# Eight-core GLA and sliding-window decoder step: weights stored by the host in the order of their loads

**Profile.** One profiled execution on the slowest core, in us unless ns is written; L12 is line 12 of the kernel. 1 busy time (PEld: TensorE's weight loads), 2 busy tenths in 40 slices (PEclk: granted clock), 3 DMA queues, 4 the chain that ended last, 5 costly groups with the idle time before them and its releaser, 6 DMA issues.

```text
span 1250.8 us, 23569 instructions; the slowest of 8 cores (1243.0 to 1250.8 us)
## 1 busy us (share of the span) xinstructions
PE 1203.6 (96%) x8450; PEld 648.5 (52%) x8450; DVE 579.6 (46%) x975; ACT 561.5 (45%) x1147; POOL 97.3 (8%) x132
## 2 busy tenths in 40 slices
PE   2899999999999999999999999999999999999995
PEld 2466674544554455445544454556655555554442
DVE  3467441136324612551356555622256555666237
ACT  4576434165416532661563333421237474766222
POOL 0100110001000100010001211100000000000001
PEclk9899999999999999999999999999999999999998
DMA  8897791444544773294529988627534345444758
GB/s 203 213 177 172 155 125 68 68 68 122 98 68 68 185 116 54 67 186 68 85 88 225 209 190 169 141 39 137 85 52 71 60 69 96 68 89 114 156 130 305
DMA packets 110808, 151.89 MB, mean 121 GB/s; under 512 B 5480, under 2 KB 84904, under 8 KB 108472
## 3 DMA queue, kind: packets, MB, share of 16 engines
q0 software_dynamic: 84048, 88.65, 43.4%
q1 hardware_dynamic: 26360, 61.60, 15.9%
q10 hardware_dynamic: 288, 0.14, 0.0%
HBM read 193.58 MB, written 29.10 MB: 178 GB/s over the span
## 4 chain that ended last, share of the span: by engine, by line
PE 91%; DMA 4%; ACT 1%; issue 1%; DVE 1%; DVEq 0%; SPq 0%; POOL 0%; ACTq 0%; POOLq 0%
PE ps L347 30%; PE ps L737 17%; PE ps L522 10%; PE ps L681 7%; PE ps L417 3%; PE ps L441 3%; DMA sb_wbuf<-w_in_a 2%; DMA arena<-xw 2%; PE ps L348 2%; PE ps L360 2%; PE ps L701 2%; PE ps L453 2%; PE ps L777 2%; PE ps L750 1%; PE ps L539 1%; PE ps L545 1%
## 5 line engine op out<-in xcount | busy, mean ns | idle before, releaser
L1188 DVE TENSOR_TENSOR arena<-ps,arena 128x512 f32<-128x512 f32 (+8 forms) x344 | 194.3, 569 | 439.8 <-PE ps L523 151.2
L347 PE MATMUL ps<-sb_wbuf,arena 128*128 128x512 bf16 (+1 forms) x1710 | 388.1, 379 | 0.0
L832 ACT ACTIVATE arena<-arena 128x512 bf16<-128x512 f32 (+8 forms) x363 | 265.0, 750 | 271.9 <-DVE arena L1188 204.8
L832 ACT ACTIVATE arena<-ps 128x512 bf16<-128x512 f32 (+8 forms) x343 | 176.6, 552 | 326.1 <-PE ps L348 101.5
L347 PEld LDWEIGHTS ps<-sb_wbuf,arena 128*128 128x128 bf16 (+1 forms) x1710 | 163.3, 98 | 196.1 <-issue 7.4
L737 PE MATMUL ps<-arena,sb_wbuf 128*128 128x384 bf16 (+1 forms) x1440 | 231.7, 314 | 0.0
L737 PEld LDWEIGHTS ps<-arena,sb_wbuf 128*128 128x128 bf16 x1440 | 139.0, 98 | 84.0 <-issue 13.6
L522 PE MATMUL ps<-arena,sb_wbuf 128*128 128x384 bf16 (+1 forms) x720 | 128.1, 330 | 0.0
L1188 DVE TENSOR_TENSOR arena<-ps,sb_gvec 128x512 bf16<-128x512 bf16 (+4 forms) x142 | 104.6, 776 | 35.5 <-PE ps L361 22.7
L1188 DVE TENSOR_TENSOR arena<-arena 128x1024 bf16<-128x1024 bf16 (+3 forms) x120 | 72.8, 613 | 58.6 <-ACT arena L832 54.3
L681 PE MATMUL ps<-sb_wbuf,arena 128*128 128x512 bf16 x432 | 99.1, 379 | 0.2 <-DVE arena L1188 0.2
(11 more groups left out here) (117 smaller groups left out, 835.5 us busy)
## 6 DMA issues: line engine op xcount, KB each, us to landing
sb_wbuf<-w_in_a POOLq DMA_DIRECT2D x24, 1024.0 KB, 14.8
arena<-xw SPq DMA_DIRECT2D x16, 1024.0 KB, 9.9
sb_wbuf<-w_in_b POOLq DMA_DIRECT2D x16, 1024.0 KB, 13.8
sb_wbuf<-w_in_a POOLq DMA_DIRECT2D x20, 512.0 KB, 16.7
arena<-xw SPq DMA_DIRECT2D x36, 256.0 KB, 7.0
arena<-st_in SPq DMA_DIRECT2D x16, 512.0 KB, 13.0
ssamp<-arena SPq DMA_DIRECT2D x16, 512.0 KB, 3.4
sb_wbuf<-w_out_a POOLq DMA_DIRECT2D x8, 1024.0 KB, 16.9
```

Of the source, the lines that this page charges most:

```text
L347: e.matmul(psum[b][:T, 0:nco], lhsT=xTt[:, k, c0:c0 + T], rhs=wt[:, k, wc:wc + nco], start=k == 0, stop=False)
L832: return e.activation(out=out, in_=in_, func=func, **kw)
L1188: return e.tensor_tensor(out=out, in0=in0, in1=in1, op=op)
```

**Timings so far.**

| | us |
|---|---|
| median of 3 runs | 1253.46 |
| lowest, highest | 1253.16, 1254.41 |
| time of the profiled execution | 1252.36 |
| its span, slowest core | 1250.8 |
| spans of its 8 cores | 1243.0 to 1250.8 |
| TensorE (PE) busy on that core | 1203.6 (96%) |
| VectorE, ScalarE, GpSimd busy | 579.6, 561.5, 97.3 |
| GpSimd's DMA queue (weights, h1s, y): 84048 packets, 88.65 MB | 43.4% of 16 engines' span |
| SyncE's DMA queue (rows, states): 26360 packets, 61.60 MB | 15.9% |

**Computes.**

```python
def gla_layer(h, s0, g_norm, w_in, w_gate_up, b_gate, g_onorm, w_out):
    xn = rmsnorm(h, g_norm)
    proj = xn @ w_in                              # [2048, 6160]: q 1024, k 1024, v 2048, r 2048, glow 16
    q, k, v, r, glow = jnp.split(proj, [...], axis=-1)
    ...
    o, S = gla_chunked(q, k, v, logg, s0)         # 4 heads, keys of 256, values of 512
    o = rmsnorm(o, g_onorm.reshape(GLA_HEADS, GLA_DV))
    o = o.reshape(B, L, GLA_VALUE_DIM).astype(h.dtype) * jax.nn.silu(r)
    return h + o @ w_out, S.astype(s0.dtype)      # [2048, 2048]

def trunk(...):
    h, S = gla_layer(...)
    kv = rmsnorm(h, g_norm_kv) @ w_kv             # [2048, 512]
    q, z = jnp.split(rmsnorm(h, g_norm_b) @ w_in_b, 2, axis=-1)   # [2048, 4096]
    o = sink_attention(q, k, v, qpos, kpos, sinks)
    h = h + (o * jax.nn.silu(z)) @ w_out_b        # [2048, 2048]
    return rmsnorm(h, g_final), S, k, v
```

**Patch.** The host stores each block of 2048 x 512 as [128 partitions, 16 row groups, 512 columns], in one piece, so that the part of a block that goes to one partition is contiguous: a load of 8 row groups reads one run of 16 KB in each partition, a quarter of a block (4 row groups) one of 8 KB; before, each was made of runs of 2 KB, and of 1 KB for q and k. Q and k of a head now lie side by side in one block, and come in two loads in place of four. The k columns of the pre-stage, two heads side by side, are stored once more as blocks of their own. Buffers, order of the loads, waits and all arithmetic stay as they are.

```diff
--- before.py
+++ after.py
@@ -117,8 +117,8 @@
     xw = din("xw", [2048, D]); xs = din("xs", [32, D])
     st_in = din("st_in", [4, 4, 256, 512])
     ck = din("ck", [4, 128, 256]); cv = din("cv", [4, 128, 256])
-    w_in_a = din("w_in_a", [D, 6160]); w_out_a = din("w_out_a", [D, D])
-    w_kv = din("w_kv", [D, 512]); w_in_b = din("w_in_b", [D, 4096]); w_out_b = din("w_out_b", [D, D])
+    w_in_a = din("w_in_a", [14, 128, 16, 512]); w_out_a = din("w_out_a", [4, 128, 16, 512])
+    w_kv = din("w_kv", [1, 128, 16, 512]); w_in_b = din("w_in_b", [8, 128, 16, 512]); w_out_b = din("w_out_b", [4, 128, 16, 512])
     wglow_d = din("wglow", [128, 16, 16]); wgu_d = din("wgu", [16, 1024])
     bgT_d = din("bgT", [128, 8]); gonT_d = din("gonT", [128, 16]); maskc_d = din("maskc", [128, 1184], BF16)
     gvec_d = din("gvec", [128, 3, 16]); gfin_d = din("gfin_bc", [128, D])
@@ -282,17 +282,17 @@
 
         WL = []
         for h in range(4):
-            WL.append((("v", h), [(w_in_a[:, 2048 + 512 * h:2048 + 512 * (h + 1)], 0)], ("pv", h, 9)))
-            WL.append((("qk", h), [(w_in_a[:, 256 * h:256 * (h + 1)], 0), (w_in_a[:, 1024 + 256 * h:1024 + 256 * (h + 1)], 256)], ("qk", h, 2, 3)))
-            WL.append((("r", h), [(w_in_a[:, 4096 + 512 * h:4096 + 512 * (h + 1)], 0)], ("r", h, 9)))
+            WL.append((("v", h), w_in_a[h], ("pv", h, 9)))
+            WL.append((("qk", h), w_in_a[4 + h], ("qk", h, 2, 3)))
+            WL.append((("r", h), w_in_a[8 + h], ("r", h, 9)))
         for blk in range(4):
-            WL.append((("oa", blk), [(w_out_a[:, 512 * blk:512 * (blk + 1)], 0)], ("oa", blk, 9)))
-        WL.append((("kv",), [(w_kv, 0)], ("kvp", 9)))
+            WL.append((("oa", blk), w_out_a[blk], ("oa", blk, 9)))
+        WL.append((("kv",), w_kv[0], ("kvp", 9)))
         for g in range(4):
-            WL.append((("z", g), [(w_in_b[:, 2048 + 512 * g:2048 + 512 * (g + 1)], 0)], ("zu", g, 2, 3)))
-            WL.append((("q", g), [(w_in_b[:, 512 * g:512 * (g + 1)], 0)], ("qu", g, 2, 3)))
+            WL.append((("z", g), w_in_b[4 + g], ("zu", g, 2, 3)))
+            WL.append((("q", g), w_in_b[g], ("qu", g, 2, 3)))
         for blk in range(4):
-            WL.append((("ob", blk), [(w_out_b[:, 512 * blk:512 * (blk + 1)], 0)], ("ob", blk, 8)))
+            WL.append((("ob", blk), w_out_b[blk], ("ob", blk, 8)))
         WN = {name: n for n, (name, _, _) in enumerate(WL)}
 
         def wtile(*name):
@@ -1620,21 +1620,16 @@
         def gpsimd(e):
             def wload(name):
                 n = WN[name]
-                _, parts, _ = WL[n]
+                _, src, _ = WL[n]
                 wb = wbuf[n % 2]
                 e.wait_ge(*at(*(WL[n - 2][2] if n >= 2 else ("ps", 2, 1) if n else ("pkt", 3, 1, 1))))
-                for ap, off in parts:
-                    nco = ap.shape[1]
-                    src = ap.rearrange("(k p) n -> p k n", p=128)
-                    for kh in range(2):
-                        last = kh == 1 and off == parts[-1][1]
-                        e.dma_start(out=wb[:, kh * 8:(kh + 1) * 8, off:off + nco], in_=src[:, kh * 8:(kh + 1) * 8, :]).then_inc(
-                            *dma(f"w{n % 2}", *name, *(() if last else (off, kh))))
+                for kh in range(2):
+                    e.dma_start(out=wb[:, kh * 8:(kh + 1) * 8, :], in_=src[:, kh * 8:(kh + 1) * 8, :]).then_inc(
+                        *dma(f"w{n % 2}", *name, *(() if kh else (kh,))))
 
 
             def kload(pair):
-                h0 = (2, 0)[pair]
-                src = w_in_a[:, 1024 + 256 * h0:1536 + 256 * h0].rearrange("(k p) n -> p k n", p=128)
+                src = w_in_a[12 + pair]
                 for q in range(4 if pair == 0 else 2):
                     nk = 4 if pair == 0 else 8
                     if pair == 0 and q == 2:
@@ -1642,7 +1637,7 @@
                     e.dma_start(out=wbuf[0][:, q * nk:(q + 1) * nk, :], in_=src[:, q * nk:(q + 1) * nk, :]).then_inc(*dma(f"wk{q}", "k", pair))
 
             def vload(h):
-                src = w_in_a[:, 2048 + 512 * HP[h]:2560 + 512 * HP[h]].rearrange("(k p) n -> p k n", p=128)
+                src = w_in_a[HP[h]]
                 for kh in range(2):
                     e.dma_start(out=wbuf[1][:, kh * 8:(kh + 1) * 8, :], in_=src[:, kh * 8:(kh + 1) * 8, :]).then_inc(
                         *dma("w1", *(("vp", h) if kh else ("first", h))))
@@ -1863,8 +1858,12 @@
     pk = lambda v: np.ascontiguousarray(f(v).reshape(16, 128).T)
     gvec = np.ascontiguousarray(np.stack([pk(g_norm_a), pk(g_norm_kv), pk(g_norm_b)], axis=1))
     bc = lambda v, n: np.ascontiguousarray(np.broadcast_to(f(v).reshape(1, n), (128, n)))
+    blocks = lambda w: np.ascontiguousarray(w.reshape(16, 128, -1, 512).transpose(2, 1, 0, 3))
+    kq = [w_in_a[:, 1024 * s:1024 * s + 1024].reshape(2048, 4, 256) for s in range(2)]
+    w_in_l = np.concatenate([blocks(w_in_a[:, 2048:4096]), blocks(np.stack(kq, axis=2).reshape(2048, 2048)),
+                             blocks(w_in_a[:, 4096:6144]), blocks(w_in_a[:, 1024:2048])[::-1]], axis=0)
     shared = dict(
-        w_in_a=w_in_a, w_out_a=w_out_a, w_kv=w_kv, w_in_b=w_in_b, w_out_b=w_out_b,
+        w_in_a=w_in_l, w_out_a=blocks(w_out_a), w_kv=blocks(w_kv), w_in_b=blocks(w_in_b), w_out_b=blocks(w_out_b),
         wglow=np.ascontiguousarray(w_in_a[:, 6144:6160].reshape(16, 128, 16).transpose(1, 0, 2)),
         wgu=f(w_gate_up)[0], gvec=gvec, gonT=pk(g_onorm_a), maskc=c["maskc"],
         bgT=np.ascontiguousarray(f(b_gate).reshape(8, 128).T),
```

**Effect.** About level: a run takes 0.49% more time than it did.

The changed kernel takes 1259.89 us (median of 12 runs) against 1254.44 us before: it is slower by 0.49%, ratio 1.0049, 95% interval 1.0033 to 1.0066. The profiled execution took 1260.37 us; its slowest core is core 4 with 1258.8 us, the others have 1246.2 to 1254.7 us. Executions in which the cores of one die, or of both, ran slower at a lower granted clock are left out of all times and ratios.

A forecast was written before the change was run, and what follows sets the result against it. TensorE was taken to bound the kernel. At the start, 3.0 (first k quarter) + 0.5 (better packed transfers) + 0.5 (second k load) = about 4 us, less some 0.5 for later row-tile waits, gave 1250.0 us, range 1245.5 to 1254.5.

The forecast's parts named there:

- the strongest way to the slower side: Row tiles 4 to 6 and following land later behind larger weight pieces, giving about 1257 us; chance of slower 0.11.
- the loads are no limit of TensorE behind the start: After the start: TensorE busy 1203.6 of 1250.8 us, its only seen matmul wait for a weight load 1.1 us.
- the change can shorten every load after the first stage and win nothing there: After the first stage: shorter loads, q and k included, win nothing, as GpSimd waits hundreds of us for TensorE's buffers.
- The rival named in the prediction: Larger weight pieces hold the DMA engines; tiles 4 and 5 land 3 us later, the next as much; slower: 0.11.
- the hoped-for gain: At the start: about 4 us in sum, less some 0.5 that later waits on row tiles take again.
- The gain at the start: First k quarter lands some 3 us sooner, tiles 4 and 5 follow; 0.5 from packing, 0.5 from second k load.
- The half idle DMA engines: During the first k load: engines busy half the stretch at 100 GB/s, read as the price of preparing many small pieces.
- The granted clock: At 37 to 50 us: down at 0.83 while TensorE idles 5.3 us, cited as room to take up the gain.

**Why the prediction was wrong.**

It forecast 1250.0 us, some 3.5 us less than the 1253.46 us it started from, with 1257 us as the strongest way to the slower side. The kernel became 0.49% slower (ratio 1.0049, interval 1.0033 to 1.0066; 1254.44 to 1259.89 us).

**The main cause** of the loss is that the longer weight packets keep the rows of x off the 16 DMA engines that both share. With runs of 16 KB a weight packet is 8 KB as written and takes 625 ns; a packet of a residual row takes 84 ns. While both queues are full as many packets of one go through as of the other (163 to 165 counted in 10 us), so the rows, which had 172 KB a us, have 30. At the start of the first output projection the rows that VectorE adds to the products (the residual) then come too late. The store of the last state goes through the row loads' queue too, and SyncE issues the fourth row load only behind it: it takes 7.2 to 8.6 us in place of 3.8 to 5.2. On core 4 that row load then lands in 14.2 us in place of 8.7. How much of the lateness is the store's and how much the row loads' own was not separated. VectorE waits 2.1 to 5.2 us for rows on each core, where it waited for none, and TensorE pauses behind it; on the worst core, behind a pause of 3.4 us, the granted clock is 0.61 over 8 us. The stretch from that stage's first matmul to the attention's first grows from 182.8 to 188.9 us on the core that sets the end, and by 1.0 to 2.1 us on the others, whose clock stays at 1.00. With only the four blocks of the output projection's weights in long runs, and all others in runs of 2 KB, the kernel lost as much as with the whole change (1.0052, 1.0029 to 1.0075). With these four alone put back to runs of 2 KB the waits for rows were gone and half of the loss was left (1.0025, 1.0015 to 1.0036). With all weights in runs of 2 KB, but the rest of the change kept, it lost nothing (1.0000, 0.9992 to 1.0009).

**That the loads are no limit of TensorE behind the start** was right: no matmul waits for weights after the change, and the four heads take 462.8 to 463.0 us in both. The conclusion from it was the step that failed: "the change can shorten every load after the first stage and win nothing there". The step put the price of faster loads behind the start at nothing: it asked what a faster load gives, not what it takes. Weights that nobody waited for came sooner at the cost of rows that VectorE was about to read. The profile before had the signs: 36 row loads of 256 KB with a median of 7.0 us to landing, and DMA engines busy for nine tenths in the two slices from 657 us on.

**The rival named in the prediction**, larger pieces that hold the engines so that row tiles land later, was the right mechanism, put in the wrong place: it priced row tiles 4 to 6 and the next at the start. Its price doesn't add up either: 3 us on tiles 4 and 5 and as much on the next are 6 us, 1259.5 us on top of 1253.46 or 1256 us with the hoped-for gain kept, and 1257 lies between. At the start the rows came no later: on core 7 tiles 4 and 5 took 9.93 us in place of 10.52. In the pre-stage a tile did come late (ScalarE waits 0.9 to 3.6 us for rows of x on all cores between 50 and 190 us, and on none before), but this does not show at the stage's end: the heads begin after 184.1 to 189.8 us, against 184.0 to 191.1. The chance of slower, 0.11, was small for a change that makes most packets of the busiest queue at least eight times as long in bytes.

**The gain at the start** was mis-sized. The quarter of the k weights was to land after 5 us in place of 8.25; it took 7.39. Tiles 4 and 5 came 0.6 us faster beside that, so 1.5 us in all were won on core 7, not 3.5, and 0.8 of them were left when its heads began. The half idle DMA engines were read as the price of preparing many small pieces. Their share did rise from 0.49 to 0.72 in that stretch, which fits that reading for the 0.86 us won; the other 7.39 us stayed, and what they consist of was not measured.

**The granted clock** was thought of only as something to win at the start (0.83 to 0.80 at 37 to 50 us: nothing won). It was lost in the output projection instead: on the worst core about (1 - 0.61) x 8 = 3.1 us, nearly as much as the pause of 3.4 us that it follows.

**A cost at the very end** was not foreseen: GpSimd's last drain, behind all stores, takes 3172 ns in place of 1620, the same in all eight cores. It adds 1.55 us of the 5.5. With the output projection's weights back in runs of 2 KB, the others long, it took 4397 ns, 2.8 us more than before the change, and that kernel's whole remaining loss (0.25%, 3.1 us) is about that. Also, one store of y is issued some 1.6 us late in every core. Neither follows the number of GpSimd's instructions: with eight loads more the change kept both, and with runs of 2 KB neither was there, with eight loads fewer or not. What sets them is open.

**What to carry to other kernels.**

When a transfer is made "more efficient" by longer runs, look at the other queue: ask which small transfers share the engines with it, and how soon behind their landing their data is wanted. Here the length of a packet, not the bytes, decided how much the neighbour got (172, 89 and 30 KB a us beside weight packets of 1, 2 and 8 KB), so the long run that suits the bulk load starves the urgent one; runs of 4 KB (ratio 0.9985, 0.9975 to 0.9994) showed no loss: the last state was stored in 3.8 to 5.5 us and VectorE waited for no row there. And a pause of TensorE of 3.4 us in a full stretch cost about twice that on the core where the granted clock fell behind it; as the slowest of eight cores sets the time, one such core is enough.

**What was not expected of the hardware.**

- Of weights and rows in flight together, as many packets of one go through as of the other, nearly exactly, at weight packets of 1, 2 and 8 KB as written: 572 to 566, 390 to 389, 163 to 165.
- A packet of weights, float32 read and bf16 written, takes 98 ns for 1 KB as written, 173 for 2 KB, 625 for 8 KB: 10.4, 11.8 and 13.1 bytes written per ns. Eight times the length saves a fifth of the time per byte.
- The last drain of GpSimd was the same to the ns in all eight cores of a kernel, and differed between kernels that differ in the lengths of the runs loaded, without an order that shows: 967 ns with all weights in runs of 4 KB, 1620 with 2 KB, 3172 with 16 KB, 4397 with 16 KB for all but the output projection's weights, 1620 with 16 KB for these alone.
